# A Mamba-2 branch on eight cores: the upper half's sequence reversed, two state chunks summed in one bank, step-size weights packed

### What is the reference?

```python
dt = softplus(dt_raw.reshape(b, L, 2, SSM_HEADS) + dt_bias)
y_fwd = ssd_chunked(xs, dt[:, :, 0], a[0], bm, cm)
y_bwd = flip(ssd_chunked(flip(xs), flip(dt[:, :, 1]), a[1], flip(bm), flip(cm)))
y = y_fwd + y_bwd + d_skip[..., None] * xs
...
# inside ssd_chunked, chunks of 128 tokens:
y_diag = einsum('bclgn,bcsgn->bcgls', cm, bm) * decay @ xdt     # within the chunk
states = einsum('bcsgn,bcgrs,bcsgrp->bcgrpn', bm, decay_states, xdt)
s_in   = scan over chunks of carry * chunk_decay + states       # state that enters a chunk
y_off  = einsum('bclgn,bcgrpn,bcgrl->bclgrp', cm, s_in, exp(acum))
```

### What was edited?

On the four cores of the upper half of each sequence (2, 3, 6, 7) the host hands in the sequence reversed in time, with the two directions' parameters swapped and the convolution's taps reversed, and reverses the output rows. The far chunk then lies on the right neighbour's side on every core. The state products of these two chunks add up in one PSUM bank, so two states per group are copied out, multiplied by C, scaled and summed in place of three. Banks change: offset products go to banks 7 and 6, the product within the chunk goes to bank 5. The order of the remaining steps is kept.

The high and low parts of the step-size weights (64 columns each) lie side by side in 128 columns. One pass over the high tokens gives both parts' products, a second over the low tokens takes the high part alone. The two halves of the 128 result rows are added when they are turned: a float32 product with a stack of two 64 x 64 identities, held in 64 new columns of the constants, replaces the transpose.

```diff
@@ -245,9 +246,7 @@
     m.q_tm = r.take(D)
     at = r.at
     m.w_dt = r.take(KT, 2 * SSMH)
-    r.at = at
-    m.w_dt_lo = r.take(KT, 2 * SSMH, split=True)
-    m.w_dt_hi = r.take(KT, 2 * SSMH, split=True)
+    m.w_dt_parts = r.take(KT, 4 * SSMH, split=True)
     m.dt_rows = r.take(SEQ)
     m.reach = r.take(9, P)
     m.step = [r.take(NDT) for _ in range(3)]
...
@@ -664,36 +663,33 @@
         if a == 0:
             pe.wait_ge(sem["tm_ready"], p * 5 + 5)
         pe.wait_ge(sem["xw_ready"], 3 * p + a + 1)
-        if p:
-
-            if a == 0:
-                pe.wait_ge(sem["off_read"], 3 * p)
-            elif a == 1:
-                pe.wait_ge(sem["y_read"], p)
-            else:
-                pe.wait_ge(sem["turn_lo"], TURN["y", p - 1] + 1)
+        if p and a == 0:
+            pe.wait_ge(sem["y_read"], p)
+        elif p and a == 1:
+            pe.wait_ge(sem["off_read"], 2 * p)
         elif a == 1:
             pe.wait_ge(sem["q_rest"], 2)
-        pe.matmul(ps[:, 5 + a], m.b_tm[:, OTHERS[a]], m.xs[:, OTHERS[a]], start=True, stop=True).then_inc(sem["st_done"], 1)
+        mm = pe.matmul(ps[:, 6 if a else 5], m.b_tm[:, OTHERS[a]], m.xs[:, OTHERS[a]], start=a < 2, stop=a != 1)
+        if a != 1:
+            mm.then_inc(sem["st_done"], 1)
     def correlate(p):
         pe.wait_ge(sem["conv_done"], 6 * p + 6)
-        pe.wait_ge(sem["st_ready"], 3 * p + 1)
+        pe.wait_ge(sem["st_ready"], 2 * p + 1)
         pe.matmul(ps[:, 5, 0:P], m.conv_b[:, OWN], m.conv_c, start=True, stop=True).then_inc(sem["cb_done"], 1)
     def offsets(p, a):
-        pe.wait_ge(sem["st_ready"], 3 * p + (2 if a == 0 else 3))
-        if a == 2:
-            pe.wait_ge(sem["cb_ready"], 2 * p + 2)
-        pe.matmul(ps[:, (6, 7, 5)[a]], m.conv_c, m.states[:, a], start=True, stop=True).then_inc(sem["off_done"], 1)
+        pe.wait_ge(sem["st_ready"], 2 * p + a + 1)
+        if a == 0 and p:
+            pe.wait_ge(sem["turn_lo"], TURN["y", p - 1] + 1)
+        pe.matmul(ps[:, 7 - a], m.conv_c, m.states[:, a], start=True, stop=True).then_inc(sem["off_done"], 1)
     def diagonal(p):
         pe.wait_ge(sem["m_ready"], p + 1)
         pe.wait_ge(sem["own_ready"], p + 1)
-        pe.wait_ge(sem["off_read"], 3 * p + 1)
         for h in range(GH):
-            mm = pe.matmul(ps[:, 6, h * 64:(h + 1) * 64], m.tu[:, h], m.xs_own[:, h * 64:(h + 1) * 64], start=True, stop=True)
+            mm = pe.matmul(ps[:, 5, h * 64:(h + 1) * 64], m.tu[:, h], m.xs_own[:, h * 64:(h + 1) * 64], start=True, stop=True)
         mm.then_inc(sem["y_done"], 1)
     def turn_y(p):
...
@@ -724,16 +720,20 @@
         pe.wait_ge(sem["w_dt_rest"], 1)
         for kt in range(KT):
-            mm = product(pe, ps[0:2 * SSMH, 2], (m.w_dt_hi[:, kt], m.w_dt_lo[:, kt]), (m.u_hi[:, kt], m.u_lo[:, kt]),
-                         kt == 0, kt == KT - 1)
+            if kt == 0:
+                pe.matmul(ps[:, 2], m.w_dt_parts[:, kt], m.u_hi[:, kt], start=True, stop=False)
+            mm = pe.matmul(ps[0:2 * SSMH, 2], m.w_dt_parts[:, kt, 0:2 * SSMH], m.u_lo[:, kt], start=False, stop=False)
+            if kt:
+                mm = pe.matmul(ps[:, 2], m.w_dt_parts[:, kt], m.u_hi[:, kt], start=False, stop=kt == KT - 1)
         mm.then_inc(sem["dt_done"], 1)
     def turn_step_sizes():
+        pe.wait_ge(sem["con_landed"], 16)
         pe.wait_ge(sem["dt_copied"], 1)
         for i, s in enumerate((OWN,) + OTHERS):
-            mm = pe.transpose(ps[:, 3, i * 2 * SSMH:(i + 1) * 2 * SSMH], m.dt_rows[0:2 * SSMH, s * P:(s + 1) * P],
-                              ident[0:2 * SSMH, 0:2 * SSMH])
+            mm = pe.matmul(ps[:, 3, i * 2 * SSMH:(i + 1) * 2 * SSMH], m.dt_rows[:, s * P:(s + 1) * P],
+                           m.con[:, CON_PAIR:CON_PAIR + 2 * SSMH], start=True, stop=True)
         mm.then_inc(sem["dt_turned"], 1)
     def running_sums():
...
@@ -1003,7 +1003,6 @@
-    offsets(0, 2)
...
@@ -1256,7 +1252,7 @@
-                act.wait_ge(sem["off_done"], 3 * g)
+                act.wait_ge(sem["off_done"], 2 * g)
...
@@ -1286,7 +1282,7 @@
-            act.wait_ge(sem["st_done"], 3 * g)
+            act.wait_ge(sem["st_done"], 2 * g)
...
@@ -1300,9 +1296,9 @@
-        act.wait_ge(sem["st_done"], 3 * p + a + 1)
-        if a == 0 and p:
-            act.wait_ge(sem["off_done"], 3 * p)
+        act.wait_ge(sem["st_done"], 2 * p + a + 1)
+        if p:
+            act.wait_ge(sem["off_done"], 2 * (p - 1) + a + 1)
...
@@ -1340,11 +1336,11 @@
-        copy(m.w_dt_hi, m.w_dt, "w_dt_split")
+        copy(m.w_dt_parts[:, :, 0:2 * SSMH], m.w_dt, "w_dt_split")
-        copy(m.dt_rows[0:2 * SSMH], ps[0:2 * SSMH, 2], "dt_copied")
+        copy(m.dt_rows, ps[:, 2], "dt_copied")
...
@@ -1544,7 +1540,6 @@
-    read_states(0, 2)
...
@@ -2062,15 +2054,15 @@
-        dve.wait_ge(sem["off_done"], 3 * p + a + 1)
+        dve.wait_ge(sem["off_done"], 2 * p + a + 1)
-        dve.tensor_tensor(heads(m.off[:, min(a, 1)]), heads(ps[:, (6, 7, 5)[a]]), e, ALU.mult).then_inc(sem["off_read"], 1)
+        dve.tensor_tensor(heads(m.off[:, a]), heads(ps[:, 7 - a]), e, ALU.mult).then_inc(sem["off_read"], 1)
-            dve.wait_ge(sem["off_read"], 3 * p + a + 1)
+            dve.wait_ge(sem["off_read"], 2 * p + 2)
...
@@ -2083,7 +2075,7 @@
-        dve.tensor_tensor(y, y, ps[:, 6], ALU.add).then_inc(sem["y_read"], 1)
+        dve.tensor_tensor(y, y, ps[:, 5], ALU.add).then_inc(sem["y_read"], 1)
...
@@ -2109,7 +2101,7 @@
-        dve.tensor_tensor(m.w_dt_lo, m.w_dt, m.w_dt_hi.bitcast(F32), ALU.subtract).then_inc(sem["w_dt_rest"], 1)
+        dve.tensor_tensor(m.w_dt_parts[:, :, 2 * SSMH:], m.w_dt, m.w_dt_parts[:, :, 0:2 * SSMH].bitcast(F32), ALU.subtract).then_inc(sem["w_dt_rest"], 1)
...
@@ -2370,7 +2362,6 @@
-    read_offset(0, 2)
...
@@ -2693,6 +2681,11 @@
+def mirrored(core):
+
+    return core % SLOTS >= SLOTS // 2
+
+
...
@@ -2720,6 +2713,7 @@
+    con[:, CON_PAIR:CON_PAIR + 2 * SSMH] = np.tile(np.eye(2 * SSMH), (2, 1))
...
@@ -2727,29 +2721,32 @@
-    taps = np.concatenate([a["conv_w"][0], a["conv_b"][0][None]])[:, chans]
+    taps = [np.concatenate([w, a["conv_b"][0][None]])[:, chans].reshape(TAPS + 1, GROUPS * CT, P).transpose(2, 1, 0).reshape(P, -1)
+            for w in (a["conv_w"][0], a["conv_w"][0][::-1])]
-        "taps": taps.reshape(TAPS + 1, GROUPS * CT, P).transpose(2, 1, 0).reshape(P, -1),
-    dtw = a["w_in"][0][:, 1536 + 2048 + 3072:][:, :2 * SSMH]
+    steps = a["w_in"][0][:, 1536 + 2048 + 3072:][:, :2 * SSMH].reshape(D, 2, SSMH)
+        back = mirrored(core)
+        order = slice(None, None, -1) if back else slice(None)
+        c, x = SLOTS - 1 - c if back else c, x[0][order]
+        a_log, dt_bias = (a[n].reshape(2, SSMH)[order].ravel() for n in ("a_log", "dt_bias"))
-            "x": x[0, c * P:(c + 1) * P], "mem": mem[0], "con": con, "reach": reach,
-            "x_all": x[0].reshape(SLOTS, P, D)[chunks].transpose(1, 0, 2).reshape(P, SLOTS * D),
-            "w_dt": dtw.reshape(KT, P, 2 * SSMH).transpose(1, 0, 2).reshape(P, -1),
-            "rows": np.concatenate([a["a_log"].ravel()[pick], a["dt_bias"].ravel()[pick], a["d_skip"].ravel(),
-                                    a["attn_sink"].ravel()]),
+            "x": x[c * P:(c + 1) * P], "mem": mem[0], "con": con, "reach": reach, "taps": taps[back],
+            "x_all": x.reshape(SLOTS, P, D)[chunks].transpose(1, 0, 2).reshape(P, SLOTS * D),
+            "w_dt": steps[:, order].reshape(KT, P, 2 * SSMH).transpose(1, 0, 2).reshape(P, -1),
+            "rows": np.concatenate([a_log[pick], dt_bias[pick], a["d_skip"].ravel(), a["attn_sink"].ravel()]),
...
@@ -2771,5 +2768,6 @@
-    y = np.concatenate([r["y_dram"] for r in results]).reshape(2, 1, SEQ, D)
+    rows = [r["y_dram"][::-1] if mirrored(core) else r["y_dram"] for core, r in enumerate(results)]
+    y = np.concatenate(rows).reshape(2, 1, SEQ, D)

```

More of the change, by code:

```diff
@@ L62 @@
 CON_BWD = CON_FWD + 3 * SSMH
-NCON = CON_BWD + 3 * SSMH
+CON_PAIR = CON_BWD + 3 * SSMH
+NCON = CON_PAIR + 2 * SSMH
 R_ALOG, R_DTB = 0, NDT
@@ L806, in scores @@
             pe.wait_ge(sem["tm_ready"], 5 * GROUPS)
-            pe.wait_ge(sem["off_read"], 3 * GROUPS)
+            pe.wait_ge(sem["off_read"], 2 * GROUPS)
             pe.wait_ge(sem["y_read"], GROUPS)
@@ L1029, in tensor_program @@
     offsets(1, 1)
-    offsets(1, 2)
     project(2, 3)
@@ L1053, in tensor_program @@
     offsets(2, 1)
-    offsets(2, 2)
     project(3, 3)
@@ L1078, in tensor_program @@
     offsets(3, 1)
-    offsets(3, 2)
     own_columns("gate", 0, 0)
@@ L1580, in scalar_program @@
     read_tile(2, 1)
-    read_states(1, 2)
     unit("z", 2, 0)
@@ L1612, in scalar_program @@
     read_states(2, 1)
-    read_states(2, 2)
     unit("z", 3, 0)
@@ L1645, in scalar_program @@
     read_key(1)
-    read_states(3, 2)
     read_value(0)
@@ L2397, in vector_program @@
     unit("z", 2, 1)
-    read_offset(1, 2)
     convolve(2, 4)
@@ L2416, in vector_program @@
     read_offset(2, 1)
-    read_offset(2, 2)
     both_ways(2)
```

(1 more changed line is left out.)

### What does the profiler show before the change?

How to read it: one execution, slowest core, us unless ns; L and a number is a source line. 1 busy time by engine, 2 the same in 40 slices (tenths; PEclk the granted TensorE clock), 3 DMA queues, 4 the chain that set the end, 5 groups by cost and what they waited for, 6 DMA issues and landing times.

```text
span 551.7 us, 6829 instructions; the slowest of 8 cores (538.2 to 551.7 us)
## 1 busy us (share of the span) xinstructions
PE 511.5 (93%) x2637; PEld 420.5 (76%) x2637; DVE 423.6 (77%) x458; ACT 348.8 (63%) x410; POOL 82.2 (15%) x122
## 2 busy tenths in 40 slices
PE   3899999987999999989997999999999989999995
PEld 2677887775778777878876798978879868787784
DVE  2777997995879989967778976177775688887895
ACT  4766585447485655558468747555657687766773
POOL 0202123513253634351100000000000000000000
PEclk9899999997999999989998999999999999999998
DMA  8952976067125821785499954239992399999961
GB/s 216 339 171 86 287 239 155 0 184 273 65 89 130 328 84 70 151 308 177 129 287 312 348 225 165 77 119 279 332 334 119 126 325 319 327 313 345 374 271 39
DMA packets 18672, 117.43 MB, mean 213 GB/s; under 512 B 2192, under 2 KB 2640, under 8 KB 5968
## 3 DMA queue, kind: packets, MB, share of 16 engines
q1 hardware_dynamic: 18640, 117.00, 64.5%
HBM read 116.43 MB, written 0.56 MB: 212 GB/s over the span
## 4 chain that ended last, share of the span: by engine, by line
PE 59%; DMA 18%; DVE 11%; ACT 6%; issue 4%; SPq 1%; DVEq 0%; ACTq 0%
PE ps L359 18%; PE ps L363 17%; PE ps L362 17%; DMA ring<-w_all_dram 12%; DMA late<-w_all_dram 5%; DVE work L2033 3%; ACT w_hi L335 2%; DVE ring L341 2%; ACT work L1214 2%; PE ps L836 2%; PE ps L677 2%; DVE work L2074 1%; PE ps L821 1%; PE ps L689 1%; PE ps L607 1%
## 5 line engine op out<-in xcount | busy, mean ns | idle before, releaser
L341 DVE TENSOR_TENSOR ring<-ring,w_hi 128x2048 fp32r<-128x2048 f32 x71 | 163.6, 2309 | 30.8 <-ACT w_hi L335 29.9
L335 ACT ACTIVATE w_hi<-ring 128x2048 fp32r<-128x2048 f32 x71 | 136.2, 1921 | 55.6 <-DMA ring<-w_all_dram 28.1
L359 PE MATMUL ps<-tokens,w_hi 128*128 128x512 f32 (+2 forms) x272 | 101.4, 373 | 3.4 <-DVE tokens L1947 2.3
L362 PE MATMUL ps<-tokens,w_hi 128*128 128x512 f32 (+2 forms) x272 | 96.5, 355 | 0.0
L1214 ACT ACTIVATE work<-ps 128x512 f32<-128x512 f32 (+4 forms) x92 | 49.7, 556 | 67.5 <-PE ps L363 35.1
L363 PE MATMUL ps<-tokens,ring 128*128 128x512 f32 (+2 forms) x256 | 92.3, 361 | 0.0
L2033 DVE SCALAR_TENSOR_TENSOR work<-work,taps,work 128x512 f32<-128x512 f32 (+1 forms) x96 | 73.1, 765 | 5.6 <-POOL work L1822 2.9
L359 PE MATMUL ps<-w_hi,work 128*128 128x512 f32 x164 | 66.0, 402 | 3.8 <-DVE work L1932 2.8
L363 PE MATMUL ps<-w_hi,work 128*128 128x512 f32 x164 | 64.5, 393 | 0.0
L359 PEld LDWEIGHTS ps<-tokens,w_hi 128*128 128x128 f32 x272 | 52.0, 191 | 14.0 <-issue 3.9
L359 PE MATMUL ps<-w_hi,tokens 128*128 128x256 f32 (+1 forms) x168 | 59.0, 351 | 1.9 <-DVE ring L341 1.9
(11 more groups left out here) (200 smaller groups left out, 836.7 us busy)
## 6 DMA issues: line engine op xcount, KB each, us to landing
ring<-w_all_dram SPq DMA_DIRECT2D x71, 1024.0 KB, 10.0
late<-w_all_dram SPq DMA_DIRECT2D x15, 1024.0 KB, 11.0
tokens<-w_all_dram SPq DMA_DIRECT2D x12, 1024.0 KB, 24.8
work<-sums_dram SPq DMA_DIRECT2D x8, 512.0 KB, 7.1
work<-x_all_dram SPq DMA_DIRECT2D x4, 512.0 KB, 7.9
ring<-w_all_dram SPq DMA_DIRECT2D x2, 512.0 KB, 12.0
late<-g_ssm_dram SPq DMA_DIRECT2D x1, 1024.0 KB, 12.3
late<-mem_dram SPq DMA_DIRECT2D x1, 1024.0 KB, 7.2
```

The source lines that it names most:

```text
L335: act.activation(m.w_hi[:, u % NR_HI], m.raw[SLOT[u]], ACT.Copy).then_inc(sem["w_hi_ready"], 1)
L341: dve.tensor_tensor(m.w_lo[SLOT[u]], m.raw[SLOT[u]], m.w_hi[:, u % NR_HI].bitcast(F32), ALU.subtract).then_inc(sem["w_lo_dve"], 1)
L359: mm = pe.matmul(out, l_hi, r_hi, start=start, stop=False)
L362: pe.matmul(out, l_hi, r_lo, start=False, stop=False)
```

### What were the times without the change?

| | |
|---|---|
| time, median of 3 runs | 550.55 us (lowest 550.39) |
| profiled execution, its own time | 553.44 us |
| its span on the slowest core (core 3) | 551.7 us |
| spans of the eight cores | 547.7, 540.1, 539.5, 551.7, 546.0, 538.6, 545.8, 538.2 us |
| granted clock of TensorE, by core | 0.982 to 0.994 |
| TensorE (PE) busy | 511.5 us, 93% of the span |
| VectorE (DVE) busy | 423.6 us, 77% |
| ScalarE (ACT) busy | 348.8 us, 63% |
| GpSimd (POOL) busy | 82.2 us, 15% |
| read from HBM | 116.43 MB |
| chain that ended last | PE 59%, DMA 18%, DVE 11%, ACT 6%, issue 4% |

### What happened to the run time?

The kernel now needs 1.1% more time.

The changed kernel took 557.3 us (median of 5 runs, 554.65 to 562.76), the kernel before 551.78 us (median of 5 runs made with them: 550.39, 550.55, 551.78, 559.23, 562.44). The ratio of the two as compared is 1.0113 with a 95% interval of 1.0079 to 1.0147: 1.1% slower, where 1% faster was forecast. It sets 556.94 and 557.3 us of the changed kernel, two executions in which each die had one or two pairs of cores at a low clock, against 550.39, 550.55 and 551.78 us of the kernel before, so it rests on five executions. In each of the five runs of the changed kernel at least one pair of neighbouring cores shows a mean granted clock of 0.93 to 0.944, and the slowest core of the run is in such a pair; without that fact the number can't be read.

What follows compares the result with a forecast made beforehand. TensorE was taken to bound the mixer's four groups, directly and through ring slots freed late. Savings of 4.8 us on TensorE and 0.7 us on VectorE took 550.5 us to 545 us, range 541 to 549.5.

Steps and rivals of the forecast that it cites:

- four offset products gone: Mixer: one of three float32 offset products goes in each of four groups, 0.86 us each, 3.4 us saved.
- eight passes gone: Mixer's step sizes: 16 passes of 512 columns replace 24, at 0.23 us a pass, 1.8 us saved.
- the turning: Turning the step sizes as a full float32 product: 0.8 us in place of 0.39, 0.4 us more.
- 0.7 us for VectorE: Mixer's groups: VectorE loses one product and one sum, about 1.4 us per group; 0.7 us of it was counted.
- The step that failed: Whole kernel: the sum started from 550.5 us and had no term for a changed clock.
- The rival that was named: Earlier releases meet other cores' loads, weight blocks take over 12.97 us, TensorE idles, clock falls: 552 us; no separate chance.
- The step that TensorE time saved passes to the end: Mixer's four groups: TensorE time saved ahead of a release brings everything behind forward by about as much; TensorE total 4.8 us.
- The step that ring slots freed late by TensorE hold the weights up: Mixer, 100 to 128 us: TensorE is the bound, and where it idles, weight blocks wait for slots it freed late.
- The term for the slowest of eight: Whole kernel: the prediction states no such term; it gives a single time of 545 us.

Runs made afterwards that it cites:

- the start altered: Changed kernel and kernel before, each with the first projection waiting for all eight blocks of the tokens' low part, TensorE idle meanwhile: 553.5 and 556.36 us.
- the two states alone: Changed kernel with the step sizes put back as before, keeping the reversed sequence and two states per group: 559.47 us.
- the packing alone: Kernel before with only the step-size weights' parts side by side and the new turning, three states per group kept: 560.17 us.
- the start's idle filled: Changed kernel, first projection held for all eight blocks, TensorE given 21 extra passes on the first block meanwhile, result overwritten: 550.99 us.

### Why was the prediction wrong?

**What was forecast.** 545 us, from 550.5 us less 5.5 us: 3.4 us for four offset products gone, 1.8 us for eight passes gone, 0.4 us added by the turning, 0.7 us for VectorE. TensorE was taken to be what holds the mixer up, by its own work and by freeing the weights' ring slots late. Measured: 557.3 us, and 1.1% slower than the kernel before.

**The main cause.** In the compared runs the two kernels ran at different clocks. On one pair of neighbouring cores or more of each execution of the changed kernel the mean granted clock of TensorE was 0.93 to 0.944; in the profiled one it fell to 0.81 just before 22 us and stayed there until about 182 us. This makes a struck pair end 11 us later in the kernel before (547.5 to 558.5 us, slower core of the pair) and 15.6 us later in the changed one (539.7 to 555.3 us). All five runs of the changed kernel had such a pair. The kernel before was taken at 550.39 to 551.78 us in three of its five runs; in 51 further runs on three chips it took 548.6 to 549.7 us in the 5 without such a pair and 558.6 us or more in the 46 with one. The profiled execution of the kernel before, in which no core was under 0.982, took 553.44 us. So those three runs had none; that is inferred from their times, as the cores' clocks were not kept. The comparison set 557 with the low clock against 551 without it.

**That the change is not what brought the low clock** was shown by running both again on one chip: the kernel before had a low pair in 22 of 23 runs (61 of 92 pairs), the changed kernel in 6 of 6 (11 of 24 pairs), and the changed kernel was the faster, 558.0 against 561.9 us in the medians. Each half of the change alone was struck about as often as the kernel before (31 and 27 of 48 pairs) and was no slower than it (559.5 and 560.2 us). Why three of five runs of the kernel before were spared in the first comparison, and none of the changed kernel's eleven, stays open: the share of struck pairs differed between chips for one and the same kernel, 61 of 92, 12 of 44 and 21 of 68.

**The step that failed.** The sum began at 550.5 us and took for granted that the clock of the profiled run, 0.982 to 0.994, would hold for the timed runs after the change. The 562.44 us among the first three times stood in plain sight and was not asked about. The rival that was named let the clock fall because TensorE idles while weights come late, and end at 552 us; what fell was the clock of cores whose TensorE had been busy for all of 18 to 21 us (cores 4 and 5 of the profiled run), to a level between the two (0.81, not 0.50) and for some 160 us.

**The step that TensorE time saved passes to the end** held at full clock: a full-clock core ended 7.5 us earlier (core 7, 538.2 to 530.7 us), with the attention's transposes, behind the mixer, 7.7 us earlier. The single terms were right on TensorE (0.86 us per offset product, 0.23 us per pass; the turning took 0.95 us in place of 0.39, so 0.56 more and not 0.4), 4.7 us together. The whole was more than the forecast 5.5 us on one chip, 7.8 us by the medians of the pairs, and less with the start altered, 4.5 us; the two states alone gave 4.6 us against 3.4 + 0.7, the packing alone 2.6 us against 1.4. The cores up to the transposes, core 7 before and after, then core 0 before and after (us, busy us and instructions of TensorE, its weight loads, VectorE, ScalarE and GpSimd, granted clock, DMA share, GB/s):

```profile
0.00:320.40 320.40, 303.70 (x1512) 245.31 (x1513) 268.60 (x324) 202.16 (x250) 81.62 (x122) 0.99 0.63 202
0.00:312.70 312.70, 295.58 (x1499) 240.94 (x1500) 265.20 (x316) 200.78 (x246) 84.51 (x122) 1.00 0.62 207
0.00:328.60 328.60, 303.74 (x1511) 245.58 (x1512) 267.95 (x324) 202.25 (x250) 78.84 (x122) 0.98 0.61 197
0.00:321.50 321.50, 299.39 (x1500) 244.59 (x1501) 261.33 (x316) 200.90 (x246) 79.65 (x122) 0.99 0.61 202
```

On core 7 no wait was won: TensorE idles 16.7 us before and 17.1 us after, and is busy 8.1 us less. 4.7 us of these are the work taken out. The rest goes with the lower clock level, a term that the sum did not have: before, core 7's clock fell to the lower level (0.50) twice, which makes 0.72 over 178 to 184 us, after TensorE had been busy for only 0.59 us of 177 to 180 us, and 0.66 over 288 to 293 us; after the change it was at 1.00 up to the transposes.

```profile
178.00:184.00 6.00, 3.93 (x11) 3.23 (x12) 6.00 (x3) 1.95 (x4) 0.00 (x0) 0.72 0.62 201
```

On core 0, the slower of its pair, both shrink: busy by 4.4 us, idle from 24.9 to 22.1 us.

**The step that ring slots freed late by TensorE hold the weights up was wrong** where the sum leant on it, at the pause from 100 to 112 us in which no weight moves. The queue that issues the weight blocks (SyncE) also loads the decays' sums of the next group, and that load waits until VectorE has finished the decays of the group before (L2061). Core 3 before, SyncE's wait, then the chain:

```profile
SPq L415 <- DVE work L2061: 60.2, 3, 24.9
109.67 1.24 DVE work L2061
110.99 0.32 SPq L418
111.83 13.26 DMA ring<-w_all_dram
```

Three such waits take 60.2 us, the longest 24.9 us. Behind it two weight blocks are issued within 2.3 us, from 111.8 us on, so it was not their slots that were missing. At this pause a step of VectorE, fed by TensorE's products, sets when the weights come, and not a slot that TensorE frees. The product and the sum that the change takes from VectorE stand between one such step and the next, so they can bring the weights forward though TensorE is busy meanwhile. How much of the gain came that way no run isolated.

**Under the low clock the gain was smaller**, 3.2 us for a struck pair. Core 4 after the change, struck, up to its transposes:

```profile
0.00:333.30 333.30, 315.62 (x1499) 260.71 (x1500) 261.12 (x316) 200.83 (x246) 77.48 (x122) 0.91 0.60 195
```

Beside core 0 of the same execution its TensorE is busy for 16.2 us more and idles 4.4 us less (17.7 against 22.1 us): a slower TensorE waits less, so there is less wait to shorten. That fits the smaller gain, was not tested by a run, and is not the whole of it, for the work taken out is 4.7 us alone at full clock.

**The term for the slowest of eight.** A time is that of the slowest core. With a pair struck in almost every run, it is the low pairs' 3 to 4 us that show in the time, and at full clock about 3 to 5 us between the slowest cores, not the 7.8 us of the typical pair: with the start altered so that no pair was struck, the two kernels were 2.9 us apart (553.5 and 556.4 us); with the start's idle filled by 4.8 us of passes, the changed kernel took 548.1 us in its free runs and the kernel before 548.6 to 548.8 us, so about 543 if the passes are taken off, which no run shows.

### What carries over to other kernels?

Before a change of 1% on eight cores is believed or dropped, set the mean granted clock of each core of each timed run beside the times, and compare cores, or runs, of one clock: here 11 to 16 us of clock stood against 3 to 8 us of work, and turned the sign. If one of three first times lies 2% over the others, the clock is the first thing to ask about, and a forecast for such a kernel needs a second peak in its range. A pause where the dense work begins can be worth more than it costs when it keeps the low clock away: the kernel before took 556.4 us with 5 us of idle and 560.8 us without, on one chip. And before a stage is put down to one engine, look at what the queue that issues its transfers waits for: here it was a step of another engine.

### What did the runs show of the hardware that was not expected?

- The granted clock of 0.81 came to pairs of neighbouring cores (0 and 1, 2 and 3, 4 and 5, 6 and 7), not to a die: in one run cores 4 and 5 had mean clocks of 0.941 and 0.938 while 6 and 7 kept 0.987 and 0.997. Both cores of a pair fell within about a microsecond of each other, each counted from its own first instruction.
- It lasted from just before 22 to about 182 us and ended while TensorE was still busy. In three other profiled executions, of three kernels, it began at 22 to 24 us and ended at 184 to 187 us: each time it held for 160 to 163 us, however much work had been done. In it a pass of 512 columns took 0.26 us in place of 0.23, and 621 matmuls went through in 152 us where a core at full clock did 725. In nine runs a pair's mean fell to between 0.835 and 0.92, and those took 567 to 596 us; they were not profiled.
- With TensorE idle for 5 us before the dense work, so that it began at 0.50 (on all 16 cores of the two profiled executions), none of 48 pairs was struck, on a chip where the kernel before had 12 of 44; with the same delay filled with passes, 6 of 52, on another chip where it had 21 of 68. What decides it stays open.
